# Masking the diagonal attention units on VectorE instead of TensorE, with a new filler order and weights laid out by tile

## Chip, cores and metric

One Trainium2 chip, 8 cores. The batch of 8 sequences is split one sequence to a core, and no core talks to another. The metric is the device time of the slowest core in microseconds. The kernel before takes 1012.73 us (median of 3 runs, 1012.42 to 1013.08).

## What is computed

A decoder block on x (8, 2048, 1024) with a conditioning vector c per sequence. Cut to what matters here:

```python
mod = silu(c) @ w_ada + b_ada                 # w_ada 1024 x 6144: shift, scale, gate, twice
h = rms_norm(x) * (1 + scale1) + shift1
b_gate, c_gate, u, q, k, v = split(h @ w_in)  # six times 512 columns
y_conv = b_gate * causal_depthwise_conv(c_gate * u, conv_w)    # 3 taps
q, k = rms_norm per head of 64                # 8 heads
z = q k^T / 8 ; causal = s < t
log_1mb = where(causal, log_sigmoid(z) - z, 0)
a = where(causal, exp(log_sigmoid(z) + reverse_cumsum_after(log_1mb)), 0) ; y_attn = a v
x = x + gate1 * (cat(rms_norm(y_conv), rms_norm(y_attn)) @ w_out)
h2 = rms_norm(x) * (1 + scale2) + shift2
x = x + gate2 * (square(relu(h2 @ w_ff1)) @ w_ff2)             # 1024 x 4096, 4096 x 1024
```

## The kernel before

Each core treats its 2048 rows in four tiles of 512. Names of tasks are those of `filler()`, `plan()` and the loops over `ORDER`.

**Fillers on TensorE.** `("A", ci)` is one 512-column slice of `mod` (lines 980 to 993; slices 0 to 3 in the head, 4, 5, 10, 11 are the gates). T transposes the normalised x (L914). Q (L928, with the head norm's sum QB, L935), V (L945) and C (L958: for each of 4 column blocks j the three parts p = 0, 1, 2 of the convolution mixer; SC, L966, sums squares) are the products with `w_in`. O (L1002) is `w_out`, N (L1009) the second transpose, F1 (L1023) and F2 (L1035) the two MLP products, in 16 steps of 64 matmuls each; steps 0 to 3 treat tile 0.

**Attention** is a chain of 160 units (tile, head pair, key block of 128), keys from the last block down. A unit's score matmuls (task PB, L1083) go to two PSUM banks, ScalarE takes u = exp(8 z) (AU, L1188), then ln(1 + u) (AL, L1196), TensorE adds the reverse cumulative sum with two triangular matrices (PA, L1046 and L1052), ScalarE takes r = exp(-sum) (AR, L1203), VectorE multiplies a = u r (VA, L1383), and TensorE multiplies with v (L1066, in the PB of three or four units later). In 64 of the 160 units the key block lies on the diagonal (`kb >= 4 * i`), with 512, 384, 256 or 128 query columns left; there TensorE adds a table of 0 and -30000 to the first 128 columns of each head's scores, as a product with the identity:

```python
if diag:
    for h in range(2):
        last = pe.matmul(ZP[:, h, qlo:qlo + 128], lhsT=ident, rhs=NEGM, start=False, stop=True, skip_group_check=True)
```

**Order.** The order of instructions on TensorE, ScalarE and VectorE is written out before the kernel is built: `plan()` runs a list scheduler over all tasks with a table of costs (`took`, `TAIL`, `SWITCH`), rates for the loads (`DMA_RATE`, `DMA_LATER`), priorities (`AGE_*`) and the sequence that `filler()` gives. TensorE takes an attention task when one is ready, else the next filler. While attention runs, fillers have three PSUM banks (5, 6, 7); a bank is free again when VectorE or ScalarE has read it. Engines execute their lists in order, so an instruction that waits holds back all behind it on its engine.

**Loads.** The queue of GpSimd casts weights from float32 to bfloat16 on the way: four `w_ada` slices (L831), `w_in` (L833, L822), x of tile 1 (L837), the other slices through one buffer `wa` (L843), then the ring of eight 1 MB slots for `w_ff1` (L825) and `w_ff2` (L828). A slice of `w_ada` or `w_in` is read as 8 x 128 runs of 512 floats, half a `w_ff` slab as 4 x 128 runs of 1024. The queue of SyncE loads x (L771, L776), the rows of `w_out` through two buffers (L779 to L784) that VectorE scales into `wog` (task W, L1313), and x again for the residual (`x1`: L790, L800).

**Shared places.** `csb` and `acc` of the convolution are one buffer. The normalised rows of tile 0 for the MLP, `xn2[0]`, lie where `wa` lies, so their producer (NS, L1327) waits for A(11). Ring slots 2 and 3 of `w_ff2` lie on `win[1]` and `win[2]`.

## Time and profile before

| what | value |
|---|---|
| median of 3 runs | 1012.73 us (1012.42 to 1013.08) |
| the profiled execution | 1011.01 us; its longest span, core 3, 1009.4 us |
| TensorE matmul busy | 942.2 us, 93% of the span, 5152 matmuls |
| VectorE busy | 691.4 us, 68%, 1045 instructions |
| ScalarE busy | 559.7 us, 55%, 763 instructions |
| casting loads (queue of GpSimd) | 34096 packets, 50.33 MB written |

The rows below are of core 3, the slowest, unless a group says another. Times are microseconds from the start of the span. "[2.37 <-DVE arena L1235]" behind a row says that the engine sat idle 2.37 us before it, until that instruction ended. The granted clock 1.00 is TensorE's 2.4 GHz, 0.50 its 1.2 GHz.

### The profile page before, as it was taken

How to read it: one execution, taken by the hardware profiler on the slowest of the kernel's cores; microseconds unless marked ns; L12 is line 12 of the kernel's file. 1: busy time of each engine (PE TensorE's matmuls, PEld its weight loads, DVE VectorE, ACT ScalarE, POOL GpSimd, SP SyncE). 2: the span in 40 equal slices, each digit the busy share in tenths (PEclk: the TensorE clock that was granted, in tenths of full speed). 3: DMA queues.
4: the chain of work that ended last, by engine and by line, in shares of the span. 5: the costliest groups of instructions: out<-in, count | busy, mean ns of one | idle time of the engine just before them, and what ended most of it. 6: DMA issues, size and time to landing. Idle time of an engine off the chain costs nothing.

```text
span 1009.4 us, 18467 instructions; the slowest of 8 cores (1002.7 to 1009.4 us)
## 1 busy us (share of the span) xinstructions
PE 942.2 (93%) x5152; PEld 413.7 (41%) x5152; DVE 691.4 (68%) x1045; ACT 559.7 (55%) x763; POOL 40.3 (4%) x55
## 2 busy tenths in 40 slices
PE   1489999999999999899999998999999999999998
PEld 1234334444434433343434343444444444444443
DVE  1167858867666997977877785877646666655557
ACT  3178789999999888989888921432231111111110
POOL 5000000000000000000000000010000000000000
PEclk9999999999999999999999998999999999999999
DMA  9999203300613439605555576037044150400013
GB/s 181 158 202 179 84 1 43 44 1 2 121 27 44 93 120 167 102 1 85 84 84 84 85 189 190 39 53 115 1 74 66 29 84 8 77 1 1 21 71 159
DMA packets 42253, 80.07 MB, mean 79 GB/s; under 512 B 1712, under 2 KB 20272, under 8 KB 42160
## 3 DMA queue, kind: packets, MB, share of 16 engines
q0 software_dynamic: 34096, 50.33, 33.1%
...
HBM read 118.73 MB, written 8.39 MB: 126 GB/s over the span
## 4 chain that ended last, share of the span: by engine, by line
PE 86%; DMA 6%; DVE 3%; issue 3%; ACT 2%; POOL 0%; DVEq 0%; ACTq 0%; POOLq 0%
PE ps L1035 22%; PE ps L1023 20%; PE ps L958 8%; PE ps L1052 5%; PE ps L928 5%; PE ps L1046 5%; PE ps L1002 4%; PE ps L1083 4%; PE ps L1066 4%; DMA arena<-w_ada 3%; PE ps L945 3%; DMA arena<-w_ff 3%; PE ps L1087 1%; DVE arena L1383 1%; ACT arena L1203 1%
## 5 line engine op out<-in xcount | busy, mean ns | idle before, releaser
L1035 PE MATMUL ps<-arena 128*128 128x512 bf16 x1024 | 231.8, 382 | 6.6 <-DMA arena<-w_ff 4.7
L1023 PE MATMUL ps<-arena 128*128 128x512 bf16 x1024 | 228.7, 379 | 0.0
L1383 DVE TENSOR_TENSOR arena<-arena 128x1024 bf16<-128x1024 f32 (+3 forms) x160 | 169.5, 1060 | 58.7 <-ACT arena L1203 55.7
L1176 ACT ACTIVATE arena<-ps 128x512 f32<-128x512 f32 x96 | 57.3, 597 | 242.2 <-PE ps L1023 239.4
L1188 ACT ACTIVATE arena<-ps 128x1024 f32<-128x1024 f32 (+3 forms) x160 | 142.7, 892 | 30.0 <-PE ps L1087 17.4
L1356 DVE TENSOR_TENSOR arena<-arena 128x512 bf16<-128x512 f32 x128 | 88.5, 692 | 96.9 <-ACT arena L1176 93.6
L1196 ACT ACTIVATE arena<-arena 128x1024 bf16<-128x1024 f32 (+3 forms) x160 | 148.3, 927 | 10.0 <-ACT arena L1188 0.4
L1203 ACT ACTIVATE arena<-ps 128x1024 f32<-128x1024 f32 (+3 forms) x160 | 141.8, 886 | 21.4 <-PE ps L1052 20.6
L1035 PEld LDWEIGHTS ps<-arena 128*128 128x128 bf16 x1024 | 98.7, 98 | 129.4 <-issue 16.2
L1023 PEld LDWEIGHTS ps<-arena 128*128 128x128 bf16 x1024 | 98.7, 98 | 117.1 <-issue 2.7
L1363 DVE TENSOR_TENSOR arena<-ps,arena 128x512 f32<-128x512 f32 x128 | 88.4, 691 | 40.5 <-PE ps L1035 39.3
L958 PE MATMUL ps<-arena 128*128 128x512 bf16 x384 | 96.8, 382 | 3.8 <-DVE arena L1260 1.6
L1365 DVE TENSOR_TENSOR arena<-arena 128x512 f32<-128x512 f32 x128 | 88.6, 692 | 13.3
L1052 PE MATMUL ps<-arena,cbf_sb 128*128 128x512 bf16 (+3 forms) x320 | 85.3, 348 | 0.6 <-ACT arena L1196 0.4
L1046 PE MATMUL ps<-arena,cbf_sb 128*128 128x512 bf16 (+3 forms) x288 | 75.7, 344 | 2.3 <-ACT arena L1203 2.1
L928 PE MATMUL ps<-arena 128*128 128x512 bf16 x256 | 63.7, 387 | 3.0 <-ACT arena L1123 2.8
L1083 PE MATMUL ps<-arena 64*128 64x512 bf16 (+3 forms) x320 | 57.4, 355 | 2.8 <-DVE arena L1235 2.4
L1002 PE MATMUL ps<-arena 128*128 128x512 bf16 x256 | 57.4, 379 | 1.4 <-DVE small L1284 1.0
L958 PEld LDWEIGHTS ps<-arena 128*128 128x128 bf16 x384 | 34.1, 98 | 41.8 <-issue 11.3
L1322 DVE SCALAR_TENSOR_TENSOR arena<-ps,small,arena 128x512 f32<-128x512 f32 x64 | 46.3, 747 | 5.5 <-DVE arena L1322 3.3
L1066 PE MATMUL ps<-arena 128*64 128x512 bf16 (+3 forms) x320 | 45.8, 361 | 1.7 <-DVE arena L1383 1.7
L1052 PEld LDWEIGHTS ps<-arena,cbf_sb 128*128 128x128 bf16 x320 | 30.2, 98 | 30.7 <-issue 3.2
...
## 6 DMA issues: line engine op xcount, KB each, us to landing
arena<-w_ff POOLq DMA_DIRECT2D x28, 1024.0 KB, 14.9
arena<-w_ada POOLq DMA_DIRECT2D x12, 1024.0 KB, 16.0
...
arena<-w_in POOLq DMA_DIRECT2D x5, 1024.0 KB, 62.6
...
```

Source lines behind the costliest of these rows:

```text
L928: last = pe.matmul(bank(BANK[g]), lhsT=win[f][:, kc, it % 4 * 128:it % 4 * 128 + 128], rhs=hT[t % 2][:, kc, :], start=kc == 0, stop=kc == 7)
L958: last = pe.matmul(bank(BANK[g]), lhsT=win[f][:, kc, j * 128:(j + 1) * 128], rhs=hT[t % 2][:, kc, :], start=kc == 0, stop=kc == 7)
L1002: last = pe.matmul(bank(BANK[task]), lhsT=src[:, j, tbi * 128:(tbi + 1) * 128], rhs=wog[:, 4 * p + j, fh * 512:(fh + 1) * 512], start=j == ...
L1023: last = pe.matmul(bank(BANK[g]), lhsT=ring[base + h][:, kc % 4, ffc * 128:(ffc + 1) * 128], rhs=h2T[t][:, kc, :], start=kc == 0, stop=kc ...
L1035: last = pe.matmul(bank(BANK[g]), lhsT=gT[s % 2][:, ffc, tbi * 128:(tbi + 1) * 128], rhs=ring[base + 2 + h][:, ffc % 4, fh * 512:(fh + 1) ...
L1046: last = pe.matmul(BP[:, h, qp:512], lhsT=COMP, rhs=sp_v[(n - 1) % 3][:, h, qp:512], start=False, stop=False, skip_group_check=True)
L1052: last = pe.matmul(BP[:, h, qlo:512], lhsT=TRI, rhs=sp_v[n % 3][:, h, qlo:512], start=start, stop=False, skip_group_check=True)
L1083: last = pe.matmul(ZP[:, h, qlo:512], lhsT=k_v[64 * h:64 * h + 64, c, kb * 128:(kb + 1) * 128], rhs=q_v[i % 2][64 * h:64 * h + 64, c, qlo: ...
L1188: act.activation(out=u_v[n % 4][:, :, qlo:512], in_=ZP[:, :, qlo:512], func=AF.Exp, scale=8.0).then_inc(a_u, 1)
L1196: act.activation(out=sp_v[n % 3][:, :, qlo:512], in_=u_v[n % 4][:, :, qlo:512], func=AF.Ln, bias=1.0).then_inc(a_sp, 1)
L1203: act.activation(out=r_v[n % 2][:, :, qlo:512], in_=BP[:, :, qlo:512], func=AF.Exp, scale=-1.0).then_inc(a_r, 1)
L1383: dve.tensor_tensor(out=a_v[n % NA][:, :, qlo:512], in0=u_v[n % 4][:, :, qlo:512], in1=r_v[n % 2][:, :, qlo:512], op=ALU.mult).then_inc(v_ ...
```

## The change

- In the 64 diagonal units the two identity matmuls go. A new VectorE task VM multiplies the first 128 columns of both heads of u (float32, in place) by a 0/1 table in bfloat16, after AU; AL of the unit waits for it (`v_m`).
- `acc` gets its own place (201 KB) beside `csb`; C's part 0 waits for the last block's part 1 instead of its part 2, and in the plan TensorE takes C's part 2 only when the third tap is done (`LATE2`).
- The head norm's Ln and Exp become two tasks (QB, QE), and these get a priority (`QFIRST`); other priorities and rates of the planner change.
- `wo32` has four buffers in place of two; two of them lie on `win[5]`.
- `xn2[0]` moves to `win[1]` (130 KB), which is ring slot 2: NS(0) waits for the last part 0 of C instead of A(11), the first `w_ff2` loads wait for the last N of tile 0. A(11) comes ahead of A(10); A(10) moves behind O(0) and C(3), and F1's first squares wait for both.
- `w_ada`, `w_in`, `w_ff1`, `w_ff2` are laid out on the host by tile, so that each partition of a load reads one run (4096 floats; 2048 for the two halves of `win[3]`).
- The second `w_ada` load waits until the second block of x has landed.

```diff
-ADA_MID = (6, 7, 8, 9, 4, 5, 10, 11)
+ADA_MID = (6, 7, 8, 9, 4, 5, 11, 10)
...
-    q += weave(qkv(3), conv(2)[:6], 6) + [("A", 4)] + conv(2)[6:15] + [("A", 5)] + conv(2)[15:] + [("A", 10)] + conv(3)[:CUT] + out(0)[:8] + [("A", 11)] + out(0)[8:] + conv(3)[CUT:] + norm2(0)
+    q3 = weave(qkv(3), conv(2)[:6], 6)
+    q += q3[:20] + [("A", 4)] + q3[20:] + [("A", 5)] + conv(2)[6:] + [("A", 11)] + conv(3)[:CUT] + out(0) + conv(3)[CUT:] + [("A", 10)] + norm2(0)
...
-DMA_RATE = 0.32
+DMA_RATE = 0.34
...
+    if k == "VM":
+        return 0.26
...
-ALIAS = True
+MASK = True
+LATE1 = None
+LATE2 = 2
+QFIRST = 1.0
+ALIAS = False
...
-AGE_A, AGE_D, AGE_S = 0.0, 0.0, 4.0
-LOOK = 60
-CUT = 18
+AGE_A, AGE_D, AGE_S = 0.5, 0.0, 10.0
+LOOK = 80
+CUT = 21
...
-        op("A", ("AL", n), ("A", ("AU", n)), ("P", ("PA", n - 2)) if n >= 3 else None)
+        if MASK and kb >= 4 * i:
+            op("D", ("VM", n), ("A", ("AU", n)))
+        op("A", ("AL", n), ("A", ("AU", n)) if not MASK or kb < 4 * i else ("D", ("VM", n)), ("P", ("PA", n - 2)) if n >= 3 else None)
...
-    wada_d = di("w_ada", [D, 6 * D], F32)
-    win_d = di("w_in", [D, DIN], F32)
+    wada_d = di("w_ada", [12 * 128, 4096], F32)
+    win_d = di("w_in", [6 * 128, 4096], F32)
...
-    acc = csb
+    acc = view(201, [128, 512], F32)
...
-    wo32 = [view(174, [128, D], F32), view(68, [128, D], F32)]
+    wo32 = [view(o, [128, D], F32) for o in (174, 68, 122, 126)]
...
-    xn2 = [view(178 if t == 0 else 170, [128, 4, D], BF16) for t in range(4)]
+    xn2 = [view(130 if t == 0 else 170, [128, 4, D], BF16) for t in range(4)]
...
-            sp.wait_ge(v_ev, VEV[("W", kc - 2)])
-            sp.dma_start(out=wo32[kc % 2], in_=wout_d[kc * 128:(kc + 1) * 128, :]).then_inc(ld_wo[kc % 2], 16)
+            if kc < 4:
+                sp.wait_ge(p_fill, last_of(("V",), (3,)))
+            else:
+                sp.wait_ge(v_ev, VEV[("W", kc - 4)])
+            sp.dma_start(out=wo32[kc % 4], in_=wout_d[kc * 128:(kc + 1) * 128, :]).then_inc(ld_wo[kc % 4], 16)
...
-            pool.dma_start(out=ring[slot], in_=wff2_d[q * 1024 + 512 * h:q * 1024 + 512 * h + 512, :].rearrange("(kc p) n -> p kc n", p=128)).then_inc(ld_ring[slot], 16)
+            pool.dma_start(out=flat(ring[slot]), in_=wff2_d[(2 * q + h) * 128:(2 * q + h + 1) * 128, :]).then_inc(ld_ring[slot], 16)
...
         for ci in ADA_HEAD:
-            pool.dma_start(out=wa_head[ci], in_=ada_src(ci)).then_inc(ld_wah[ci], 16)
+            if ci == 1:
+                pool.wait_ge(ld_xs[0][1], 16)
+            pool.dma_start(out=flat(wa_head[ci]), in_=ada_src(ci)).then_inc(ld_wah[ci], 16)
...
         pool.wait_ge(p_fill, last_of(("V",), (3,)))
+        pool.wait_ge(v_ev, VEV[("W", 7)])
         pool.wait_ge(v_ev, VEV[("QB", 3, 7)])
         w1_load(0, 0, 0)
...
         w1_load(0, 1, 1)
+        pool.wait_ge(p_fill, FILL[("N", 0, 7)])
         w2_load(0, 0, 2)
...
-                                 start=True, stop=not diag, tile_position=(64 * h, 0), skip_group_check=True)
-            if diag:
-                for h in range(2):
-                    last = pe.matmul(ZP[:, h, qlo:qlo + 128], lhsT=ident, rhs=NEGM, start=False, stop=True, skip_group_check=True)
+                                 start=True, stop=True, tile_position=(64 * h, 0), skip_group_check=True)
...
-                act.wait_ge(a_u, n + 1)
+                if DIAG(n):
+                    act.wait_ge(v_m, MASKS[n] + 1)
+                else:
+                    act.wait_ge(a_u, n + 1)
...
-                dve.wait_ge(p_fill, FILL[("A", 11)])
+                dve.wait_ge(p_fill, FILL[("C", 3, 3, 0)])
...
+                if s == 0:
+                    dve.wait_ge(p_fill, max(FILL[("A", 10)], FILL[("A", 11)]))
...
+            elif x[0] == "VM":
+                n = x[1]
+                qlo = qlo_of(n)
+                d = u_v[n % 4][:, :, qlo:qlo + 128]
+                dve.wait_ge(a_u, n + 1)
+                dve.tensor_tensor(out=d, in0=d, in1=KEEP.unsqueeze(1).broadcast_to([128, 2, 128]), op=ALU.mult).then_inc(v_m, 1)
...
-        "w_ada": f(inputs["w_ada"]),
+        "w_ada": lay(f(inputs["w_ada"]).reshape(8, 128, 12, 512).transpose(2, 1, 0, 3)),
...
-    cb[:, C_NEGM:C_NEGM + 128] = np.where(ar[:, None] >= ar[None, :], -30000.0, 0.0)
+    cb[:, C_NEGM:C_NEGM + 128] = (ar[:, None] < ar[None, :])
```

## Rows read from the trace of the kernel before

**Rows 1.** Spans and mean granted clock of the cores.

```profile
core 0: 1002.8 us, clock 0.998
...
core 3: 1009.4 us, clock 0.993
```

**Rows 2.** Windows: PE, PEld, DVE, ACT, POOL busy, PEclk, DMA share, GB/s.

```profile
68.00:112.00 44.00, 40.25 (x268) 18.62 (x268) 35.33 (x63) 33.79 (x58) 0.00 (x0) 0.96 0.81 155
112.00:160.00 48.00, 46.46 (x264) 19.19 (x263) 31.63 (x56) 37.56 (x55) 0.00 (x0) 0.96 0.07 23
160.00:380.00 220.00, 215.26 (x1342) 91.87 (x1340) 169.77 (x269) 201.35 (x259) 7.40 (x8) 1.00 0.30 59
380.00:433.00 53.00, 48.48 (x285) 20.12 (x284) 46.41 (x70) 47.32 (x58) 2.22 (x3) 1.00 0.72 119
433.00:592.00 159.00, 157.24 (x816) 62.46 (x815) 123.17 (x159) 131.43 (x146) 8.93 (x12) 1.00 0.48 80
...
655.00:1006.00 351.00, 349.39 (x1664) 160.12 (x1664) 220.10 (x324) 70.30 (x121) 8.94 (x12) 1.00 0.27 53
```

**Rows 3.** Waits of TensorE: us in total, times, longest.

```profile
PE ps L992 <- DMA arena<-w_ada: 12.5, 3, 6.1
PE ps L1035 <- DMA arena<-w_ff: 4.7, 1, 4.7
```

**Rows 4.** Timeline, TensorE around a diagonal unit: start, length, instruction.

```profile
182.85 0.28 PE L1087 MATMUL ps<-cbf_sb 128*128 128x128 bf16 x2
182.97 0.38 PE L1046 MATMUL ps<-arena,cbf_sb 128*128 128x256 bf16 x2
```

**Rows 5.** Casting queue, 13 to 39 us, then 744 to 760: packets, MB, share.

```profile
q0 software_dynamic: 3834, 3.86, 107.4%
...
q0 software_dynamic: 1056, 2.10, 81.2%
```

**Rows 6.** Timeline, TensorE in the head: the last w_ada slice, the first scores.

```profile
39.37 0.99 PE L992 MATMUL ps<-scbf,arena 128*128 128x1 bf16 x32 [6.12 <-DMA arena<-w_ada]
...
67.78 0.23 PE L1083 MATMUL ps<-arena 64*128 64x128 bf16 x2 [2.37 <-DVE arena L1235]
```

**Rows 7.** Timeline, TensorE, idle times ahead of fillers and of attention.

```profile
111.73 1.02 PE L958 MATMUL ps<-arena 128*128 128x512 bf16 x4 [1.65 <-DVE arena L1260]
...
424.09 0.59 PE L1046 MATMUL ps<-arena,cbf_sb 128*128 128x512 bf16 x2 [1.63 <-ACT arena L1203]
...
431.30 0.61 PE L1009 MATMUL ps<-cbf_sb,arena 128*128 128x128 bf16 x8
```

**Rows 8.** Windows, columns as in rows 2: three stretches of low clock.

```profile
614.00:621.00 7.00, 5.17 (x13) 1.84 (x14) 1.38 (x2) 0.00 (x0) 0.00 (x0) 0.53 0.58 209
...
68.00:72.00 4.00, 4.00 (x16) 1.37 (x16) 3.14 (x6) 1.87 (x4) 0.00 (x0) 0.57 1.18 162
112.00:116.00 4.00, 4.00 (x18) 1.52 (x16) 1.88 (x4) 2.91 (x5) 0.00 (x0) 0.58 0.01 4
```

**Rows 9.** Timeline, GpSimd's queue: issues of w_ff loads, two at a time.

```profile
456.70 1.49 POOL L825 DMA_DIRECT2D arena<-w_ff  x2 [57.80 <-PE ps L1023]
...
589.34 1.48 POOL L828 DMA_DIRECT2D arena<-w_ff  x2 [25.20 <-PE ps L1035]
```

**Rows 10.** DMA issues: KB each, median us from issue to landing.

```profile
arena<-w_ff POOLq DMA_DIRECT2D x28, 1024.0 KB, 14.9
```

**Rows 11.** Timeline, core 0: F2 of step 3 behind its load.

```profile
611.61 13.11 PE L1035 MATMUL ps<-arena 128*128 128x512 bf16 x59 [2.00 <-DMA arena<-w_ff]
```

**Rows 12.** Instructions by line and form: xcount, busy, mean ns.

```profile
L1087 PE MATMUL ps<-cbf_sb 128*128 128x128 bf16 x128 | 18.4, 226 | 0.0
...
L1383 DVE TENSOR_TENSOR arena<-arena 128x256 bf16<-128x256 f32 x16 | 6.7, 416 | 1.5 <-ACT arena L1203 1.5
```

**Rows 13.** Timeline, ScalarE handing over to VectorE.

```profile
185.62 0.63 ACT L1138 ACTIVATE arena<-arena 128x512 f32<-128x512 f32 x1
...
186.37 0.75 DVE L1235 SCALAR_TENSOR_TENSOR arena<-ps,vecs_sb,arena 128x512 bf16<-128x512 f32 x1 [0.32 <-ACT arena L1138]
```

More of the change, by code:

```diff
@@ L125, in modes @@
         return first + "v"
-    return first + ("f" if UNITS[n][2] >= 4 * UNITS[n][0] else "s")
+    return first + ("f" if UNITS[n][2] >= 4 * UNITS[n][0] and not MASK else "s")
 def took(e, t):
@@ L141, in took @@
                 s += w(n) + (SWITCH["v", "s"] if s else 0)
-                if UNITS[n][2] >= 4 * UNITS[n][0]:
+                if UNITS[n][2] >= 4 * UNITS[n][0] and not MASK:
                     s += 0.11 + SWITCH["s", "f"]
@@ L278, in plan @@
                    ("D", ("C",) + last + (2 if ALIAS else 1,)) if p == 0 and n else None, ("D", ("CT",) + last + (2,)) if p == 1 and n else None)
+                if p == 2 and LATE2 is not None:
+                    ops[("P", g + (0,))].append(("D", ("CT", t, j, LATE2)))
+                if p == 1 and n and LATE1 is not None:
+                    ops[("P", g + (0,))].append(("D", ("CT",) + last + (LATE1,)))
                 if p == 1:
@@ L616, in count @@
         k = x[0]
-        if k in ("VA", "VY", "VS"):
+        if k in ("VA", "VY", "VS", "VM"):
             continue
@@ L631 @@
 FILL, AEV, VEV = count()
+DIAG = lambda n: UNITS[n][2] >= 4 * UNITS[n][0]
+MASKS = [sum(1 for m in range(n) if DIAG(m)) for n in range(NU)]
 ARENA = 207872
@@ L740, in build @@
     ld_win3b = sem("ld_win3b")
-    ld_wo = [sem("ld_wo%d" % i) for i in range(2)]
+    ld_wo = [sem("ld_wo%d" % i) for i in range(4)]
     ld_x1 = [sem("ld_x1_%d" % i) for i in range(4)]
@@ L1268, in part @@
                 dve.wait_ge(v_ev, VEV[("CT", t, j, n - 1) if n else ("C", t, j, 1)])
+                if n == 0 and SCS.index(("SC", t, j)):
+                    dve.wait_ge(v_ev, VEV[("C",) + SCS[SCS.index(("SC", t, j)) - 1][1:] + (2,)])
                 if n == 0:
```

70 lines of the change are left out of this document (41 added, 29 removed).

## The prediction

> **What bounds the kernel now.** I read the spans of the cores first, then busy times by stretch, then TensorE's waits, then single places in the timeline. The cores do the same work, yet they end 6.6 us apart [rows 1]: part of the time is lost at a place that not all share. By stretches [rows 2], TensorE is the bound nearly throughout: 349.4 of 351 us busy behind 655, 215.3 of 220 from 160 to 380, 157.2 of 159 from 433 to 592. So a matmul taken out there moves the end by its own time, as long as what feeds TensorE keeps up. It is idle in four kinds of places. In the head it waits for `w_ada`, 12.5 us in three waits, the last until 39.4 us [rows 3, 6]. Around the start of attention it waits 2.4 us for VectorE's last Q/K product [rows 6], and the granted clock is 0.57 from 68 to 72 and 0.58 from 112 to 116, which is mostly the 1.2 GHz level [rows 8]; the second fall follows an idle time of 1.65 us for a bank of C [rows 7]. From 380 to 433, where O(0) and N(0) come, it is idle 53 - 48.5 = 4.5 us [rows 2]. And F2 of step 3 stands 4.7 us for its weights [rows 3], behind which the clock is 0.53 for 7 us [rows 8]. Core 0 waits 2.0 us at the same place [rows 11] and ends 6.6 us earlier.
>
> ScalarE and VectorE are the engines to keep in mind: from 68 to 592 ScalarE is busy 451.5 of 524 us and VectorE 406.3 (sums of the five rows) [rows 2], so 72.5 and 117.7 us are free.
>
> **The change, part by part**, against the profiled execution, 1011.0 us, which is 1.7 below the median of 1012.7.
>
> *Mask off TensorE.* From the first identity matmul to the next instruction is 182.97 - 182.85 = 0.12 us [rows 4]; 128 matmuls [rows 12] make 64 such places, all before 592, where TensorE is the bound: 64 x 0.12 = -7.7 us. Bounds: 0 if TensorE spends the freed time waiting, -7.7 otherwise. I take all of it, since TensorE went straight on behind the mask in the row shown.
>
> *Mask on VectorE.* No row shows this operation. The nearest is the float32 product of the same 256 elements, 0.416 us [rows 12]; a table in bfloat16 does not shorten the other operand, so I take it: 64 x 0.416 = 26.6 us more on VectorE, 117.7 free becomes 91. What it costs is the wait. AL of the unit now stands behind AU, a hand-over, VM and a hand-over. From ScalarE's end at 185.62 + 0.63 = 186.25 to VectorE's start at 186.37 is 0.12 us [rows 13]; with 0.12 each way (the way back is taken as equal) that is 0.66 us, and more where VectorE is in a longer instruction. Behind the waiting AL stands all of ScalarE's list: AR of earlier units, the squares of Q. The cover is that the plan sets other work of ScalarE between AU and AL, and that u has four buffers. If the cover holds it costs 0; if every wait were open it would be the 73 us of the slow rival below. I take +2, near the covered end, because 72.5 us of free ScalarE time stand against 42 us of bare wait.
>
> *Weights laid out by tile.* In the head the casting queue takes 107.4% x 16 engines x 26 us / 3.86 MB = 116 us of engine time for a MB written, in pieces of 1 KB; with `w_ff`'s 2 KB pieces it is 81.2% x 16 x 16 / 2.10 = 99 [rows 5]. So twice the piece is 15% cheaper, and after the change pieces are larger still. But a share above 100% means that an engine has several pieces in flight, so piece time overstates elapsed time. I take 6% of some 34 us, the 39.4 us to the last slice [rows 6] less about 5 until the loads run (an estimate): -2.0 us; bounds 0 and 15%, -5.1. The new wait of the second `w_ada` load for the second block of x holds up GpSimd's whole queue, `w_in` and x of tile 1 included; I cost it at nothing since the first slice's 2 MB read lie ahead of it, and it shows as a longer wait at L992 if that cover is too short.
> The Trainium skill (DMA: Bandwidth & Descriptors, Specifications) puts the smallest transfer at line rate at 512 B; by it the pieces were long enough and this term is 0. The 15% between the two rows speaks against it, without showing an end time.
>
> *Start of attention.* QB and QE first, and `acc` apart from `csb`, go at the 2.4 and 1.65 us, and if the idle time goes so may the low clock behind it, which costs about 0.43 x 4 = 1.7 us twice [rows 6 to 8]. Together 7.5 us; bounds 0 and -7.5. Which instruction is late next is VectorE's read of the next bank, and VM takes turns with it, so I take -3.
>
> *O(0) to F1.* With `xn2[0]` off `wa` and four `wo32` buffers, NS(0) no longer waits for A(11). Of 4.5 us idle [rows 2], of which one wait for AR is 1.63 [rows 7], I take -2.5 (0 to -4.5). The price is on GpSimd's queue: the first `w_ff2` loads go only behind the last N, about 432 [rows 7], and are wanted when F1 of step 0 is through, which is what the load at 456.7 waited for [rows 9]. Issue to landing is 14.9 us [rows 10], so 447 against 456.7: nothing lost, with 10 us in hand; the next `w_ff1` load behind it in the queue goes at 456.7 anyway. The second `w_ff1` load waits for SC of C's last block, which moves behind O(0); I put it at 0 as A(10) and N(0) stand between. The wait for W(7) is done when that queue comes to it; SyncE's loads of `w_out` go earlier. F1's first squares wait for A(10) and A(11), which stand ahead of N(0) on TensorE, so at no cost; C's waits among VectorE's own instructions are met in the order of its list.
>
> *F2 of step 3.* Its second load goes out at 589.3 with x1 loads beside it [rows 9], and TensorE starts at 615.8 after its 4.7 us; the clock behind costs 0.47 x 7 = 3.3 [rows 3, 8]. Full gain -8.0, none 0. A load 6% faster in those 26 us lands 1.6 us earlier and leaves a wait of 3.1; core 0 shows that a short wait costs no more than itself (59 matmuls in 13.11 us [rows 11]). So 1.6 + 3.3 = -5.
>
> Sum: -7.7 + 2 - 2.0 - 3 - 2.5 - 5 = -18.2, or 992.8 on the scale of the profiled execution and **994.5** on that of the median.
>
> **Rivals.**
> *All stalls go.* The two stall terms in full and nothing for VM: -3.0 - 4.5 - 2 = 9.5 less, 985. For it: larger pieces of `w_ff` against x1's 4 KB ones in the same 26 us may let the weights pass. Against: nothing in the rows says that a longer piece goes first, and by bytes both would keep their shares.
> The skill's same page (Queues, rings and completion order) says that an engine goes round its queues packet by packet, which would give longer packets the larger share here; no row tests it.
> *The layout buys nothing.* Head 0, F2's stall stays: 994.5 + 2.0 + 5 = 1001.5. For it: the pieces already keep all engines above 100% busy in the head [rows 5]. Against: the 15% per MB. It is what the 512 B rule above would give.
> *VectorE holds the banks.* Banks are not freed sooner, since VM comes between the reads: TensorE's 7.7 turn into waiting and O(0) to F1 gains nothing, 994.5 + 7.7 + 2.5 = 1004.7. For it: VectorE is busy 46.4 of 53 us from 380 to 433; against: only few of the 64 units lie there, and it has a quarter or so free elsewhere [rows 2].
> *VM in the chain, slower.* If nothing lies between AU and AL, each diagonal unit costs ScalarE 0.66 us plus about half a 1 us instruction of VectorE, 1.15 x 64 = 73 us, which is all that ScalarE has free. Attention then ends 73 us later; F1 and F2 of step 3 can cover 2 x 13.8 (64 matmuls at the pace of core 0's 59 make 14.2 and a little less), some 28. With the other gains of 20.2: 1012.7 + 73 - 28 - 20.2 = 1037. It turns slower where a unit's open wait is (28 + 20.2) / 64 = 0.75 us on average. Against: ScalarE has other work in its list nearly always.
>
> **Chances.** Forecast 0.50 (988 to 1000), all stalls go 0.12, layout buys nothing 0.18, VectorE holds the banks 0.12, VM in the chain 0.08. The range 983 to 1006 takes in the forecast with its bounds and the two rivals near 1003, and leaves out the slow one and the tails. A measurement of this kernel tells about 0.2%, 2 us, from no change. The slow rival and a tail of the fourth give 0.09 slower, a further 0.04 lie within 0.2%, 0.87 are faster.
>
> **What would show it.** L1087's group is gone and TensorE's busy time is down by about 7; a group of 64 VectorE products of 256 elements near 0.42 us stands in its place; ScalarE's ln shows little idle time until VectorE. The casting queue has far fewer packets, and the last slice of `w_ada` is used near 37 us. The wait of L1035 for `w_ff` is under 3 us and the low clock near 615 gone. I am wrong if ScalarE waits over 20 us for VM, if TensorE's idle time from 68 to 592 grows, or if the first F2 or F1 waits for its weights.

## The result, and the profile after

The changed kernel takes 1004.89 us (median; the runs behind it lie between 1004.62 and 1005.15), the kernel before 1012.58 us on the same chip: ratio 0.9922 with the interval 0.9907 to 0.9937. That is 7.7 us less where 18.2 were forecast. The profiled execution is the one of 1004.89 us (before: 1011.01). Some executions of any of these kernels take 3 to 17% longer because the cores of one die show a lower granted clock throughout; every time and ratio here is of the others.

First the spans of the cores after, as in [rows 1]. They lie 3.8 us apart, where 6.7 us lay between them.

```profile
core 1: 1003.2 us, clock 0.996
...
core 3: 999.4 us, clock 0.998
```

The rows below are of core 1, the slowest, where nothing else is said. The windows with the bounds of [rows 2] (PE, PEld, DVE, ACT, POOL busy, PEclk, DMA share, GB/s):

```profile
68.00:112.00 44.00, 39.72 (x239) 17.54 (x239) 38.90 (x74) 32.45 (x58) 0.00 (x0) 0.96 0.69 139
112.00:160.00 48.00, 46.07 (x294) 19.91 (x293) 40.39 (x78) 39.16 (x58) 0.54 (x1) 1.00 0.19 51
160.00:380.00 220.00, 210.28 (x1233) 85.85 (x1232) 168.48 (x276) 196.76 (x259) 3.69 (x7) 0.99 0.29 65
380.00:433.00 53.00, 49.27 (x286) 20.20 (x285) 50.68 (x83) 45.43 (x57) 0.53 (x1) 1.00 0.27 46
433.00:592.00 159.00, 156.19 (x800) 61.62 (x798) 127.25 (x171) 133.08 (x148) 7.38 (x14) 1.00 0.53 91
655.00:1000.00 345.00, 343.42 (x1638) 157.28 (x1635) 214.93 (x314) 67.56 (x115) 6.44 (x12) 1.00 0.27 54
```

Look at 160 to 380: TensorE was idle 4.7 of 220 us there and is idle 9.7 now. It has fewer matmuls to do, and stands more.

TensorE's waits, as in [rows 3], and some places of the timeline, as in [rows 6, 7, 9, 11] (start, length, instruction, idle time before it and what ended it). Lines of the changed kernel: L1021 is A, L957 Q, L987 C, L1031 O, L1052 F1, L1064 F2; of attention L1111 are the scores, L1075 and L1081 PA, L1215 AU, L1226 AL, L1233 AR, L1421 VA, L1427 the new VM. In the experiments a line can stand a few numbers off.

```profile
PE ps L1021 <- DMA arena<-w_ada: 12.9, 3, 5.7
PE ps L1075 <- ACT arena L1233: 3.7, 7, 1.0
```

```profile
15.70 1.06 ACT L1133 ACTIVATE arena<-arena 128x1024 bf16<-128x1024 f32 x1 [10.96 <-DMA arena<-x]
...
17.43 1.58 POOL L858 DMA_DIRECT2D arena<-w_ada  x3 [15.21 <-DMA arena<-x]
...
43.17 0.99 PE L1021 MATMUL ps<-scbf,arena 128*128 128x1 bf16 x32 [5.69 <-DMA arena<-w_ada]
...
47.98 8.89 PE L957 MATMUL ps<-arena 128*128 128x512 bf16 x28 [2.82 <-ACT arena L1148]
...
244.73 1.87 PE L957 MATMUL ps<-arena 128*128 128x512 bf16 x4 [1.06 <-DVE small L1308]
...
437.09 2.76 PE L1052 MATMUL ps<-arena 128*128 128x512 bf16 x12
...
612.38 13.98 PE L1064 MATMUL ps<-arena 128*128 128x512 bf16 x64
...
662.84 2.54 PE L1052 MATMUL ps<-arena 128*128 128x512 bf16 x11
```

The last slice of `w_ada` is used at 43.17 where 39.37 was [rows 6]: the head is longer. The wait for `w_ff` in F2 of step 3 [rows 3] is gone: from 612.38 the 64 matmuls of L1064 run without idle time, and no core shows a low clock near 614 any more.

To place all this I read four points from each core's timeline: the first Q product, the first product of F1 of step 0, the first of F1 of step 4, and the end. Medians of the eight cores, in us (the kernels below the second row are the experiments; "rest" is from F1 of step 4 to the end):

| kernel | to first Q | Q to F1(0) | F1(0) to F1(4) | rest | slowest core | ratio to before |
|---|---|---|---|---|---|---|
| before | 44.5 | 387.0 | 234.3 | 340.2 | 1009.4 | 1 |
| after | 47.1 | 388.9 | 225.8 | 340.4 | 1003.2 | 0.9922 |
| e1 mask on TensorE, new order | 46.1 | 390.4 | 229.4 | 341.2 | 1009.3 | 0.9989 |
| e2 before, mask on VectorE | 44.6 | 399.4 | 235.6 | 340.1 | 1021.8 | 1.0128 |
| e3 old layout throughout | 44.8 | 388.9 | 228.7 | 340.4 | 1006.3 | 0.9990 |
| e4 old layout in the head | 44.5 | 389.7 | 225.7 | 340.3 | 1001.3 | 0.9921 |
| x1 no mask | 47.0 | 383.9 | 225.7 | 340.3 | 999.6 | 0.9885 |
| x2 products written aside | 46.9 | 388.9 | 225.7 | 340.3 | 1002.9 | 0.9925 |
| x3 mask on TensorE, order kept | 47.4 | 388.8 | 226.9 | 340.3 | 1004.6 | 0.9940 |
| x4 priorities changed | 45.1 | 387.1 | 229.1 | 340.3 | 1002.7 | 0.9925 |
| y1 no wait for x | 53.2 | 388.5 | 225.7 | 340.4 | 1008.3 | 0.9976 |
| y2 old head, wait kept | 45.5 | 390.1 | 225.7 | 340.3 | 1004.1 | 0.9920 |
| y3 mask on GpSimd | 46.1 | 387.6 | 228.7 | 340.3 | 1006.3 | 0.9946 |
| y4 the same, old head | 45.2 | 388.6 | 228.7 | 340.3 | 1004.5 | 0.9940 |
| z1 old priorities | 46.0 | 398.7 | 225.8 | 341.2 | 1013.7 | 1.0035 |
| z2 old list of fillers | 47.1 | 397.9 | 229.1 | 340.9 | 1016.8 | 1.0089 |

So the change loses 2.6 us in the head, loses 1.9 from Q to F1 of step 0, where 53 of the 64 diagonal units lie (522 VectorE instructions there with their products, 469 without, below), and gains 8.5 between F1 of step 0 and of step 4. Most of this gain is the one stall at F2 of step 3 and what followed it. A part is no gain: the new order has one attention unit more ahead of F1 of step 0 (2242 matmuls from Q to there with the mask on TensorE in x3, 2234 before), so its time changes columns.

### The profile page after: what moved, and what is told of

Its sections match the earlier page's. It is cut to its first block, busy times and chain, and to the rows that moved or that the text cites. A ratio compares the mean times of both kernels' runs of the same rounds, so it can differ in the third digit from the quotient of the medians.

```text
span 1003.2 us, 18395 instructions; the slowest of 8 cores (999.4 to 1003.2 us)
## 1 busy us (share of the span) xinstructions
PE 933.2 (93%) x5024; PEld 405.6 (40%) x5024; DVE 709.5 (71%) x1109; ACT 552.3 (55%) x763; POOL 28.2 (3%) x55
## 4 chain that ended last, share of the span: by engine, by line
PE 86%; DMA 4%; ACT 4%; issue 4%; DVE 2%; ACTq 0%; SPq 0%; DVEq 0%; POOL 0%; POOLq 0%
PE ps L1064 22%; PE ps L1052 22%; PE ps L987 8%; PE ps L1081 6%; PE ps L1031 5%; PE ps L957 5%; PE ps L1075 5%; PE ps L1111 4%; PE ps L1095 4%; DMA arena<-w_ada 2%; PE ps L974 2%; DMA arena<-x 1%; ACT arena L1233 1%; PE ps L1017 1%; PE ps L964 1%
## 5 line engine op out<-in xcount | busy, mean ns | idle before, releaser
L1064 PE MATMUL ps<-arena 128*128 128x512 bf16 x1024 | 229.0, 379 | 2.3 <-DVE arena L1394 2.3
L1052 PE MATMUL ps<-arena 128*128 128x512 bf16 x1024 | 228.8, 379 | 0.0
L1421 DVE TENSOR_TENSOR arena<-arena 128x1024 bf16<-128x1024 f32 (+3 forms) x160 | 169.6, 1061 | 58.4 <-ACT arena L1233 56.0
L1233 ACT ACTIVATE arena<-ps 128x1024 f32<-128x1024 f32 (+3 forms) x160 | 142.7, 892 | 32.6 <-PE ps L1081 31.8
L1226 ACT ACTIVATE arena<-arena 128x1024 bf16<-128x1024 f32 (+3 forms) x160 | 148.3, 930 | 21.2 <-DVE arena L1427 15.0
L1215 ACT ACTIVATE arena<-ps 128x1024 f32<-128x1024 f32 (+3 forms) x160 | 143.1, 894 | 18.9 <-PE ps L1111 18.7
L1064 PEld LDWEIGHTS ps<-arena 128*128 128x128 bf16 x1024 | 98.1, 98 | 122.7 <-issue 7.9
L1052 PEld LDWEIGHTS ps<-arena 128*128 128x128 bf16 x1024 | 98.1, 98 | 118.8 <-issue 4.1
L987 PE MATMUL ps<-arena 128*128 128x512 bf16 x384 | 95.2, 379 | 5.4 <-ACT arena L1161 1.4
L1081 PE MATMUL ps<-arena,cbf_sb 128*128 128x512 bf16 (+3 forms) x320 | 85.4, 349 | 2.3 <-ACT arena L1226 1.3
L1075 PE MATMUL ps<-arena,cbf_sb 128*128 128x512 bf16 (+3 forms) x288 | 76.0, 346 | 3.7 <-ACT arena L1233 3.7
L957 PE MATMUL ps<-arena 128*128 128x512 bf16 x256 | 66.2, 396 | 4.1 <-ACT arena L1148 2.8
L1111 PE MATMUL ps<-arena 64*128 64x512 bf16 (+3 forms) x320 | 57.5, 355 | 1.7 <-ACT arena L1215 1.6
L1031 PE MATMUL ps<-arena 128*128 128x512 bf16 x256 | 57.9, 379 | 0.3 <-issue 0.3
L987 PEld LDWEIGHTS ps<-arena 128*128 128x128 bf16 x384 | 33.4, 97 | 46.2 <-issue 13.9
L1095 PE MATMUL ps<-arena 128*64 128x512 bf16 (+3 forms) x320 | 45.2, 359 | 0.8 <-DVE arena L1421 0.8
L1081 PEld LDWEIGHTS ps<-arena,cbf_sb 128*128 128x128 bf16 x320 | 30.2, 98 | 33.2 <-issue 6.0
```

Of the source, the lines that this page charges most:

```text
L957: last = pe.matmul(bank(BANK[g]), lhsT=win[f][:, kc, it % 4 * 128:it % 4 * 128 + 128], rhs=hT[t % 2][:, kc, :], start=kc == 0, stop=kc == 7)
L987: last = pe.matmul(bank(BANK[g]), lhsT=win[f][:, kc, j * 128:(j + 1) * 128], rhs=hT[t % 2][:, kc, :], start=kc == 0, stop=kc == 7)
L1031: last = pe.matmul(bank(BANK[task]), lhsT=src[:, j, tbi * 128:(tbi + 1) * 128], rhs=wog[:, 4 * p + j, fh * 512:(fh + 1) * 512], start=j == ...
L1052: last = pe.matmul(bank(BANK[g]), lhsT=ring[base + h][:, kc % 4, ffc * 128:(ffc + 1) * 128], rhs=h2T[t][:, kc, :], start=kc == 0, stop=kc ...
L1064: last = pe.matmul(bank(BANK[g]), lhsT=gT[s % 2][:, ffc, tbi * 128:(tbi + 1) * 128], rhs=ring[base + 2 + h][:, ffc % 4, fh * 512:(fh + 1) ...
L1075: last = pe.matmul(BP[:, h, qp:512], lhsT=COMP, rhs=sp_v[(n - 1) % 3][:, h, qp:512], start=False, stop=False, skip_group_check=True)
```

## The experiments

### The mask, taken by itself

Two kernels first: the changed one with the mask back on TensorE, and the kernel before with nothing but the mask moved. In both the list of all engines is worked out anew, as the planner does when its costs change.

```diff
 (e1, from the changed kernel)
-MASK = True
+MASK = False
...
-    KEEP = cbf[:, C_NEGM:C_NEGM + 128]
+    NEGM = cbf[:, C_NEGM:C_NEGM + 128]
...
+            if diag:
+                for h in range(2):
+                    last = pe.matmul(ZP[:, h, qlo:qlo + 128], lhsT=ident, rhs=NEGM, start=False, stop=True, ...)
```

> The changed kernel with the mask back on TensorE (two identity products in each of the 64 diagonal units, no VM, order planned anew for it); all else as in the changed kernel. Theory W (VM's wait between AU and AL gives back on ScalarE what TensorE saves): the mask's move is worth little by itself, so this run is within 2 us of the changed kernel's 1005.0. Rival P (the idle time comes from the rest of the new plan, and the mask's 64 x 0.12 us are really gained): this run is 7 to 8 us slower than the changed kernel, about 1012.5.

Measured: 1010.14 us, ratio 0.9989 (0.9980 to 0.9998). With a plan of its own for each side, the mask's move is worth 0.67% or 6.8 us: close to rival P's 7 to 8. Not all of it is the mask: e1's plan has a wait of 3.27 us ahead of N that the changed kernel's has not (663.72, core 1).

```diff
 (e2, from the kernel before)
+            op("D", ("VM", n), ("A", ("AU", n)))
...
-            if diag:
-                for h in range(2):
-                    last = pe.matmul(ZP[:, h, qlo:qlo + 128], lhsT=ident, rhs=NEGM, start=False, stop=True, ...)
...
+            elif x[0] == "VM":
...
+                dve.tensor_tensor(out=d, in0=d, in1=KEEP..., op=ALU.mult).then_inc(v_m, 1)
```

> The kernel before with the mask moved to VectorE and nothing else (order planned anew for it, old layout of the weights, old places). Theory W: within 2 us of the kernel before, 1010.5 to 1014.5, TensorE's work 7 us less and its idle time 5 to 8 us more. Rival P: 7 to 8 us faster than before, about 1005.

Measured: 1024.07 us, ratio 1.0128 (1.0115 to 1.0142), 13 us slower; neither theory had that. With the product in it the planner puts another order, and from Q to F1 of step 0 the kernel takes 399.4 us in place of 387.0. The two runs contradict each other as long as the order changes with the mask. So the next three keep the changed kernel's order to the letter, and differ in the mask alone.

```diff
 (x1, from the changed kernel: the diagonal blocks are not masked at all)
-                if DIAG(n):
-                    act.wait_ge(v_m, MASKS[n] + 1)
-                else:
-                    act.wait_ge(a_u, n + 1)
+                act.wait_ge(a_u, n + 1)
...
             elif x[0] == "VM":
...
-                dve.tensor_tensor(out=d, in0=d, in1=KEEP..., op=ALU.mult).then_inc(v_m, 1)
+                pass
 (x2, from the changed kernel: where qlo is not 0 the product goes into columns that nobody reads)
-                if DIAG(n):
+                if DIAG(n) and not qlo:
...
-                dve.tensor_tensor(out=d, in0=d, in1=KEEP..., op=ALU.mult).then_inc(v_m, 1)
+                dve.tensor_tensor(out=u_v[n % 4][:, :, 0:128], in0=d, in1=KEEP..., op=ALU.mult).then_inc(v_m, 1)
 (x3, as x1, with TensorE's two matmuls of the mask put back behind each diagonal unit)
```

> The changed kernel in its own written-out order, with no mask at all: VM is skipped and AL waits for AU alone (the causal mask inside the diagonal blocks is left out). Theory W (the wait for VM is what keeps TensorE idle): 4 to 7 us faster than the changed kernel, ratio to the kernel before 0.985 to 0.988. Rival Q (VM costs little, at most the 1 to 2 us of a wait that reaches TensorE, and the idle time belongs to the rest of the order): within 2 us of the changed kernel, ratio 0.990 to 0.993.

> The changed kernel in its own order; in 48 of the 64 diagonal units (those with fewer than 512 columns) VM writes to unused columns and AL does not wait for it, so VectorE's work stays and the wait goes (the mask of these units is left out). Theory W: three quarters of the gain of the run without a mask, ratio 0.986 to 0.989. If VectorE's 26.7 us are what costs: as the changed kernel, ratio 0.992, while the run without a mask is faster. Rival Q: both as the changed kernel.

> The changed kernel in its own order with the mask back on TensorE (two identity products in each of the 64 units), VM skipped, AL waiting for AU. By 64 x 0.12 us of TensorE and no wait for VM: theory W 1 to 3 us slower than the changed kernel, ratio 0.993 to 0.996 (7.7 lost, 5 to 7 gained); rival Q 6 to 8 us slower, ratio 0.998 to 1.000.

Measured: without any mask 1001.22 us, ratio 0.9885 (0.9871 to 0.9899); with the products written aside 1004.68, 0.9925 (0.9909 to 0.9941), the same as after; with the mask on TensorE 1006.05, 0.9940 (0.9925 to 0.9956). So in one and the same order TensorE's mask costs 0.9940 - 0.9885 = 0.55%, 5.6 us, and VectorE's product 0.9922 - 0.9885 = 0.37%, 3.7 us. The move is worth the difference, some 1.8 us, which the intervals of after and x3 do not tell from nothing. x1 lies between its two expected ranges, x2 came out as its second reading had it, and x3 lies in the range of theory W, though the wait turns out not to be the cause.

The windows from the first Q to F1 of step 0 show how, one row a kernel. After, core 1, and after, core 3:

```profile
47.98:437.10 389.12, 366.80 (x2135) 152.03 (x2135) 308.13 (x522) 328.63 (x455) 5.81 (x11) 0.99 0.36 77
...
46.20:433.00 386.80, 364.43 (x2134) 151.60 (x2134) 308.01 (x522) 328.55 (x455) 5.81 (x11) 1.00 0.34 77
```

No mask, core 2:

```profile
46.00:429.10 383.10, 363.20 (x2135) 151.72 (x2136) 293.08 (x469) 327.65 (x455) 5.83 (x11) 1.00 0.35 78
```

Mask on TensorE in the same order, core 3, and the kernel before, core 3:

```profile
47.90:436.50 388.60, 369.61 (x2242) 158.06 (x2243) 293.63 (x469) 328.07 (x455) 5.82 (x11) 1.00 0.34 77
```

```profile
44.20:432.90 388.70, 370.19 (x2234) 157.87 (x2235) 292.30 (x467) 334.46 (x453) 9.62 (x11) 0.99 0.44 83
```

TensorE's busy time is 369.61 with the mask and 363.20 without: 6.4 us for 53 units, 0.12 each, as the prediction had it. Its idle time is the first number less the second: 18.5 before, 19.0 with the mask on TensorE, 19.9 without a mask, and 22.3 and 22.4 in the changed kernel. So the 53 products cost 2.4 us of idle time. Core 1 has 2.4 us more busy time than core 3 for the same matmuls: that is a lower clock, and it stands behind one of the new waits. The window 240 to 260, after, core 1 and then core 3:

```profile
240.00:260.00 20.00, 17.81 (x153) 7.81 (x151) 14.09 (x22) 17.68 (x24) 0.53 (x1) 0.91 0.32 55
...
240.00:260.00 20.00, 17.59 (x169) 8.57 (x167) 16.21 (x29) 19.18 (x25) 1.06 (x2) 1.00 0.44 76
```

No mask, core 2:

```profile
240.00:260.00 20.00, 18.73 (x145) 8.48 (x144) 14.99 (x24) 18.80 (x24) 0.53 (x1) 1.00 0.56 103
```

At 244.73 (timeline above) Q waits 1.06 us for VectorE, whose list is late; without the product the same wait is 0.74 us, and all eight cores keep their clock there. With it, six of the eight are at the 1.2 GHz level for 3.4 us, cores 3 and 4 not. But without the product five of the eight have such a stretch elsewhere, near 362 or 420 us (core 7: clock 0.91 from 415 to 435), so a lower clock can't be put down to the product, and the 5.0 us between 383.9 and 388.9 in the table mix cores with and without one. On two cores that keep their clock from 74 us on, core 3 after and core 2 without a mask, the rows above give 386.8 and 383.1 us: 3.7 us, as by the timed ratios, of which 2.5 are idle time.

Is it the wait of ScalarE for the product, which the prediction priced, or the work on VectorE? ScalarE's waits from Q to F1 of step 0, after and then with the products written aside:

```profile
ACT arena L1226 <- DVE arena L1427: 12.4, 19, 1.5
```

```profile
ACT arena L1226 <- DVE arena L1427: 2.8, 5, 1.1
```

The wait shrinks from 12.4 to 2.8 us (the 16 units with 512 columns still have it) and the time does not move. So the wait is hidden and the work is not: what costs is that 64 instructions stand in VectorE's list ahead of those that free TensorE's banks and feed Q. The sums of TensorE's waits in this stretch say the same: for VectorE 5.0 us without the products, 7.1 with them, 6.9 with them written aside; for ScalarE 16.1, 15.5 and 16.0.

Then the product was given to an engine that has next to nothing to do, GpSimd, between its loads, in the changed kernel's order, and once more with the head's old layout.

```diff
 (y3, y4, in GpSimd's list, each ahead of the first load that comes after its unit)
+        def keep(n):
...
+            pool.wait_ge(a_u, n + 1)
+            pool.tensor_tensor(out=d, in0=d, in1=KEEP..., op=ALU.mult).then_inc(v_m, 1)
```

> The changed kernel in its own order, but the 64 multiplications by the 0/1 table run on GpSimd, between its loads, in place of VectorE. Leaving the mask out altogether gave 0.9885 in this order, on VectorE it is 0.9922, and that the left side waits for it cost nothing that could be measured. Theory V (what costs is the queue of VectorE): most of the 3.7 us comes back, ratio 0.9885 to 0.9905, as long as GpSimd's operation stays under some 1.2 us. Rival G (a slower engine: its operation takes over 1.2 us, or stands behind a load's issue, and the waits of ScalarE reach TensorE): ratio 0.992 or more, and TensorE's waits for the left and right sides of the units (3.7, 1.3 and 1.0 us in the changed kernel's stretch to 604 us) grow.

> As the last one, with w_ada and w_in in the old layout and without the wait for x. If the head's 3 us and VectorE's queue were both to come back: 0.986 to 0.988. As the old head alone left the ratio at 0.9921, because a wait of 1.5 to 2.6 us and a longer low clock near 62 us took its place, the likelier is the ratio of the last one within 0.001.

Measured: 1007.49 us, ratio 0.9946 (0.9933 to 0.9959), and 1006.39, 0.9940 (0.9926 to 0.9954): nothing of the 3.7 us comes back, and both medians lie above after's 0.9922, with intervals that still overlap. The product on GpSimd by line, and ScalarE's wait for it, on core 0:

```profile
L878 POOL TENSOR_TENSOR arena<-arena,cbf_sb 128x256 f32<-128x256 f32 x64 | 62.8, 981 | 245.5 <-ACT arena L1247 245.5
```

```profile
ACT arena L1258 <- POOL arena L878: 22.0, 27, 2.9
```

0.98 us is below the 1.2 that the expectation allowed, and still ScalarE's wait goes to 22.0 us with single waits of 2.9. VectorE's relief is there (387.6 from Q to F1 of step 0, 1.3 less), but F1(0) to F1(4) takes 2.9 more: in attention's last units TensorE now waits 2.1 us for ScalarE, where after it does not wait for it at all. So rival G held, though its bound was wrong.

### The layout, taken by itself

```diff
 (e3: all four weights in the old layout, no wait for x; e4: w_ada and w_in alone)
-    wada_d = di("w_ada", [12 * 128, 4096], F32)
+    wada_d = di("w_ada", [D, 6 * D], F32)
...
-            if ci == 1:
-                pool.wait_ge(ld_xs[0][1], 16)
```

> The changed kernel with all weights in the old layout (pieces of 512 and 1024 floats) and without the wait of the second w_ada load for x; the written-out order is that of the changed kernel. Theory L (16 KB pieces crowd out x's 4 KB ones in the head, and x1's at the end of attention): Q starts 3 to 4 us earlier, near 44.5, but F2 of step 3 waits again 2 to 5 us and low clock follows on some cores, 3 to 8 us: 1005 to 1009. Rival: the layout matters to the head alone and F2's wait went with the new order: 1001.

> As the run before, but only w_ada and w_in go back to the old layout; w_ff stays laid out by tile; no wait of the second w_ada load. Theory L: Q starts near 44.5 and F2 of step 3 does not wait: 1001 to 1002, the head's 3.8 us gained back. Rival (the head's loss is from something else, the order on TensorE, say): 1005 as the changed kernel.

Measured: e3 1009.29 us, 0.9990 (0.9972 to 1.0009); e4 1002.94, 0.9921 (0.9908 to 0.9934). The order is the same in all three. In e3 the stall of F2 of step 3 is back, on its slowest core as large as in [rows 3]:

```profile
PE ps L1062 <- DMA arena<-w_ff: 4.6, 1, 4.6
```

e3 and e4 differ in the layout of `w_ff` alone, and that is worth 0.9990 - 0.9921 = 0.69%, 7.0 us: about what the whole change gains. The mask, the order and the places together, e3 against the kernel before, can't be told from nothing, and the head's layout with its wait makes no difference to the ratio (e4 and after). The layout ends the stall, but the order has a part in it. With the old layout the wait is 0 to 4.6 us by core in the new order, 2.0 in the median, and was 2.0 to 4.8 before, 3.8 in the median. The load goes out when F2 of step 2 is through, and from there to the first matmul of F2 of step 3 are 21.3 us before (588.8 to 610.1, core 3) and 23.1 after (589.3 to 612.4, core 1), so the new order gives it 1.8 us more. F1(0) to F1(4) is 234.3 before, 228.7 in e3 and 225.7 in e4 in the median, 231.8 on the core of e3 that waits longest.

Why does a longer piece land sooner? Packets, MB written and share of 16 engines of the casting queue (q0, `w_ff`) and of SyncE's (q1, x1) while both were at work, before (core 3) from 598 to 612 us and after (core 1) from 600 to 606:

```profile
q0 software_dynamic: 580, 1.16, 51.9%
q1 hardware_dynamic: 575, 2.29, 50.5%
```

```profile
q0 software_dynamic: 109, 0.76, 77.6%
q1 hardware_dynamic: 109, 0.45, 23.7%
```

As many packets of one as of the other, both times. With pieces of 2 KB against x1's 4 KB the weights had half of the engines' time, with 8 KB more than three quarters.

In e4 the head is 2.6 us shorter than after, as theory L had it, and a part of this is lost at once (389.7 against 388.9); but by the ratio e4 is level with after, and the 1001 to 1002 us that theory L promised against 1005.0 did not come. Core 5 of e4, a place of the timeline and a window:

```profile
63.75 0.38 PE L962 MATMUL ps<-arena,cbf_sb 128*128 128x512 bf16 x1 [2.57 <-DVE arena L1263]
```

```profile
60.00:70.00 10.00, 5.28 (x18) 1.46 (x17) 7.82 (x13) 6.39 (x14) 0.00 (x0) 0.72 1.09 215
```

The profiled cores end 1.7 us earlier than after in the median, the timed ratio is the same; a difference of this size is within the interval.

What in the head costs the time, the long pieces or the new wait of GpSimd's queue? Two kernels, each with one of the two:

```diff
 (y1, from the changed kernel: no wait; y2, from the changed kernel: w_ada and w_in in the old layout, and the wait kept)
-            if ci == 1:
-                pool.wait_ge(ld_xs[0][1], 16)
```

> The changed kernel without the Pool queue's wait for x's second block ahead of the second w_ada slice; the new layout stays. In the changed kernel the first T of norm 0 starts at 24.0 to 24.7 us and Q at 46.2 to 48.4 (before: 20.2 to 21.6 and 43.7 to 45.0). Theory S (the long pieces of the new layout are what keeps x back, whatever waits): all four slices now lie beside x, so x and with it T come still later, at 26 us or more, and Q no earlier than 46. Rival R (the wait itself costs: the slices are asked for late): Q is back at 43.5 to 45.5 though T may be late. Ratio 0.990 to 0.996 for both.

> The changed kernel with w_ada and w_in in the old layout, but with the wait for x's second block ahead of the second w_ada slice kept. Theory S: x lies beside one slice of short pieces alone, so T starts at 20.5 us or earlier, and Q at 43.5 to 45.5, as without the wait (44.0 to 45.4). Rival R: T is early too, but Q stays at 46 to 48.5, as the slices are asked for late. Ratio 0.990 to 0.995.

Measured: y1 1010.19 us, 0.9976 (0.9966 to 0.9986), above the range that both theories had given; y2 1004.29, 0.9920 (0.9904 to 0.9935). In y1 each of the four blocks of x comes late, here on ScalarE of core 6:

```profile
15.86 1.06 ACT L1131 ACTIVATE arena<-arena 128x1024 bf16<-128x1024 f32 x1 [10.92 <-DMA arena<-x]
24.55 1.06 ACT L1131 ACTIVATE arena<-arena 128x1024 bf16<-128x1024 f32 x1 [7.54 <-DMA arena<-x]
32.51 1.06 ACT L1131 ACTIVATE arena<-arena 128x1024 bf16<-128x1024 f32 x1 [4.86 <-DMA arena<-x]
39.83 1.06 ACT L1131 ACTIVATE arena<-arena 128x1024 bf16<-128x1024 f32 x1 [6.17 <-DMA arena<-x]
```

The first transposes start at 43.3 us (median of the cores) where they start at 24.4 after and 20.5 before. With the short pieces and the wait (y2) they start at 21.4. So the long pieces keep x back, and the wait is what saves the changed kernel from worse: theory S. Of the 2.6 us that Q starts later, 1.6 go with the pieces (47.1 against 45.5 in y2) and 1.0 with the wait (45.5 against 44.5 in e4). Before, the first block of x was there much earlier; ScalarE of core 3:

```profile
7.55 1.06 ACT L1108 ACTIVATE arena<-arena 128x1024 bf16<-128x1024 f32 x1 [2.77 <-DMA arena<-x]
```

The queues show the size of it: packets, MB written and share of 16 engines of the casting queue (q0, `w_ada`) and of SyncE's (q1, x). Before and after from 4 to 16 us:

```profile
q1 hardware_dynamic: 557, 2.02, 52.6%
q0 software_dynamic: 678, 0.69, 42.2%
```

```profile
q0 software_dynamic: 134, 0.97, 56.9%
q1 hardware_dynamic: 321, 1.15, 34.1%
```

y1 from 13 to 39 us, where the two together hold the engines all the time (78.4% and 21.7%):

```profile
q0 software_dynamic: 492, 3.34, 78.4%
q1 hardware_dynamic: 477, 1.70, 21.7%
```

492 packets of one against 477 of the other, at 6.8 and 3.6 KB written each: the queues get packet for packet here as at F2 of step 3, so the queue with the longer packets gets the larger share. The Trainium skill (DMA: Bandwidth & Descriptors, Queues, rings and completion order) has an engine take a packet from each of its queues in turn; the counts agree, 492 to 477. A packet of the Trainium skill is a bundle of several descriptors; whether the turn goes by single pieces or by bundles, these counts do not show.

By themselves the longer pieces cost the same per MB. After, the casting queue from 13 to 39 and from 744 to 760 us, as in [rows 5]:

```profile
q0 software_dynamic: 396, 2.85, 77.0%
...
q0 software_dynamic: 199, 1.37, 53.7%
```

That is 77.0% x 16 x 26 / 2.85 = 112 us of engine time for a MB where it was 116, and 53.7% x 16 x 16 / 1.37 = 100 where it was 99. The Trainium skill's smallest size at line rate, 512 B (DMA: Bandwidth & Descriptors, Specifications), which the prediction set against its own figure, agrees with this: the pieces of before were long enough.

### The order, taken by itself

One kernel has the head of e4 and other constants of the planner, among them the costs that the runs had shown by then; two put back one half each of what the change did to the order.

```diff
 (x4, from e4)
-AGE_A, AGE_D, AGE_S = 0.5, 0.0, 10.0
+AGE_A, AGE_D, AGE_S = 0.25, 0.0, 15.0
-DMA_RATE = 0.34
+DMA_RATE = 0.32
 (and CUT = 24, QFIRST = 2.0, 0.328 for VM, no wait for x in the plan)
 (z1, from the changed kernel: AGE_A = 0.0, AGE_S = 4.0, LOOK = 60, QFIRST = 0.0)
 (z2, from the changed kernel: the list of fillers, ADA_MID and CUT of before)
```

> The changed kernel with w_ada and w_in in the old layout, no wait of the second w_ada load, and an order planned anew: loads at 0.32, VM at 0.328 us (the measured rate and the throughput of the 256-element product in the planner's own formula), priorities and CUT other (0.25, 15, QFIRST 2, CUT 24). If the changed kernel's middle stretch loses to an order planned on too cheap a VM and too fast loads, F1 of step 0 starts 5 us or more earlier and the time is 995 to 999 on the scale of 1005.0 (ratio 0.983 to 0.987). Rival (the order's quality in the planner does not carry over): 1001 to 1007, ratio 0.989 to 0.995.

> The changed kernel with the order worked out anew by the priorities of before: no head start for attention's operations on ScalarE (0.5 to 0), slow work of VectorE held back by 4 in place of 10, no head start for Q, a look-ahead of 60 in place of 80. The changed kernel takes 388.9 us from the first Q to F1 of step 0 (median of the cores) and TensorE is idle 22.3 of 389.1 us there. Theory M (idle time only moves from place to place): 387 to 391 us, ratio 0.990 to 0.995. Rival A (the new priorities give the gain back): 385 us or less, ratio 0.989 or lower. Rival B (the priorities are what keeps the stalls at Q and C away): 393 us or more, ratio over 0.996.

> The changed kernel with the list of fillers of before from the Q of tile 3 on: A(4) and A(5) behind them, A(10) ahead of C's last tile, A(11) in the middle of O(0), the cut at 18, and w_ada slices 10 and 11 loaded in the old turn. Buffers, priorities, mask and layout as in the changed kernel. Theory M: 387 to 391 us from the first Q to F1 of step 0, ratio 0.990 to 0.995. Rival A (the new list gives the gain back): 385 or less, ratio 0.989 or lower. Rival B (the list is what carries O(0) to F1): the 4.5 us of idle time from O(0) to N(0) come back, 391.5 or more, ratio 0.995 to 0.998.

Measured: x4 1004.85 us, 0.9925 (0.9911 to 0.9940); z1 1015.39, 1.0035 (1.0024 to 1.0046); z2 1021.71, 1.0089 (1.0066 to 1.0112). The gain that x4's constants promised did not come, as the rival had it: it takes 1.8 us less than after from Q to F1 of step 0, 3.3 more from there to F1 of step 4. In z1 and z2 rival B held, in z2 by more than it had said, and the theory that idle time only moves fell: with the product on VectorE, either half of the old order costs some 9 to 10 us from Q to F1 of step 0 (398.7 and 397.9), about what e2 shows with the whole old order (399.4). z1 has a wait behind F1 of step 0 as well, ahead of N, like the one at 663.72 in e1; core 4:

```profile
669.78 2.79 PE L1038 MATMUL ps<-cbf_sb,arena 128*128 128x128 bf16 x32 [3.41 <-DVE arena L1370]
```

## Why the prediction was wrong, point by point

**The direction and the rough place were right, the size was not:** 7.7 us of 18.2. The prediction's own sign of being wrong came: TensorE's idle time from 68 to 592 is 16.3 us in the rows before and 22.5 after. By the table, the terms went as follows.

*Weights laid out by tile, the head: wrong in sign.* Forecast -2.0, measured +2.6 (median of the cores; +3.8 between the slowest). Two steps failed. "Twice the piece is 15% cheaper" was read from two rows of different loads; in the same stretch of the head the longer piece costs 112 us per MB against 116, so there was next to nothing to gain. And the wait of the second `w_ada` load went in with "I cost it at nothing since the first slice's 2 MB read lie ahead of it". That looked at the queue that waits. What counted was the other queue: the first slice's long pieces took the engines from x, whose first block was used at 15.70 us (7.55 before), and all `w_ada` behind x's second block went out at 17.43. y1 shows that it is the pieces: without the wait x comes still later.

*F2 of step 3: right place, too small.* Forecast -5, out of 0 to -8.0. On core 3 wait and low clock are gone in full, the 8.0: from F1 of step 0 to F1 of step 4 it took 236.2 us before and takes 225.7, and the rest of these 10.5 is the mask's 1.1 (226.9 against 225.8) and the attention unit that changed sides. In the median, 8.5 in all, less than 8.0 was there to be gained, since three cores had shown no low clock at that place. The step that failed is the load's gain: it was to land only 6% earlier and leave a wait of 3.1. Between 609 and 613 us the casting queue writes nothing more; with the issue at 589.88 the load took some 19 us, where it took from 589.34 until 615.8. The cause is the turn by packets, `w_ff`'s pieces against x1's, as the rows under e3 show. The rival "all stalls go" named it and was given too little, and the prediction did not see that the same rule, in the head, takes the time from x. e3 shows that without the layout the stall stays, smaller by the 1.8 us that the order gives.

*Start of attention and O(0) to F1: did not come.* Forecast -3 and -2.5. The single stalls are gone, the time is not: with the mask on TensorE, the new order takes 388.8 us from Q to F1 of step 0 and the old one 387.0, with one attention unit less. The step that failed is "which instruction is late next is VectorE's read of the next bank". The sums of TensorE's waits in that stretch on core 3, before, are 13.1 us for VectorE and 6.2 for ScalarE; in x3, 5.2 for VectorE and 15.0 for ScalarE. The list had been changed so that VectorE is asked earlier, and ScalarE came next. Some of x3's rows:

```profile
PE ps L1075 <- ACT arena L1234: 3.1, 5, 1.0
...
PE ps L987 <- ACT arena L1165: 2.2, 2, 1.3
...
PE ps L1112 <- ACT arena L1219: 1.6, 2, 1.4
PE ps L1081 <- ACT arena L1227: 1.5, 6, 0.4
```

The new order is not idle for that: with the product on VectorE the old one costs 9 to 10 us more (z1, z2). It pays for the move, and leaves no gain beside it. Why ScalarE's results come late in it, though ScalarE is less busy (328.07 against 334.46 us), stays open.

*Mask off TensorE: right in the price.* Forecast 0.12 us a unit; 6.4 us for 53 units, 0.12 each. As time it is worth 5.6 of the 7.7 us (x3 against x1), since TensorE's idle time grows by 0.9 where the mask goes.

*Mask on VectorE: right instruction, wrong price.* 64 products of 418 ns, 26.7 us, against the forecast 0.416 and 26.6:

```profile
L1427 DVE TENSOR_TENSOR arena<-arena,cbf_sb 128x256 f32<-128x256 f32 x64 | 26.7, 418 | 1.2 <-ACT arena L1215 1.0
```

The term was +2, for the wait of ScalarE. Measured it is 3.7 by the timed ratios, and x2 shows that none that can be measured is the wait (15.0 us in all, below the 20 that the prediction set as its mark). It is VectorE's place in freeing banks and feeding Q. The free time of VectorE, 91 us in the sum, said nothing of this: TensorE waits for single results, not for sums.

*The rivals.* "VectorE holds the banks" gave 1004.7, and 1004.9 came out; its mechanism is half of the truth (by the table the mask's gain from Q to F1 of step 0 does turn into waiting, 4.9 us off TensorE against 5.0 on VectorE), while the other half of the agreement is luck, two errors that cancel, the head and F2 of step 3. "VM in the chain" did not happen: ScalarE's waits for the product are 1.5 us at most.

*The sum.* Forecast less measured, by the medians of the cores: head 2.6 + 2.0 = 4.6 us too good; from Q to F1 of step 0, with 53 of 64 parts of the mask's terms, -6.4 + 1.7 - 3 - 2.5 = -10.2 against +1.9, 12.1 too good; from F1 of step 0 to F1 of step 4, -5 - 1.3 + 0.3 = -6.0 against -8.5, 2.5 too cautious. That is 14.2 of the medians' difference to the forecast; the slowest core gained 2 us more than the median (1009.4 to 1003.2 against 1006.4 to 1002.1), as the stall that is gone had lain on some cores more than on others. What the timed 7.7 has beyond these 6.2 is the difference between the profiled execution of before, 1011.01, and its median.

None of the runs shows a kernel that is faster than the changed one beyond the interval and that does the whole work; e4 and y2 stand level with it.
